# Norming and turning the rows of x tile by tile, and moving the first weight conversion, in the first stage of a hybrid RWKV-7 / attention / PEER layer

## What was changed

Each tile of x is now normed by itself: after its Square, VectorE takes the mean and the reciprocal of that tile, ScalarE the square root, VectorE scales the tile, and TensorE turns it (the loop over tiles is now the outer one). ScalarE takes the root of a tile before the Square of the next. A Sqrt on a column that VectorE has set to one stands ahead of everything on ScalarE. The high part of slab 0 is written after the copy of bank 0 and no longer before it. On VectorE the four norms now stand ahead of the two operations on the parameters.

```diff
@@ -449,11 +449,12 @@
         @block.tensor
         def _(pe):
             pe.wait_ge(S["con"], 16)
-            pe.wait_ge(S["xn"], NT)
-            for k in range(KD):
-                for t in range(NT):
+            for t in range(NT):
+                pe.wait_ge(S["xn"], t + 1)
+                for k in range(KD):
                     last = pe.transpose(ps[:, k, t * P:(t + 1) * P], m.xin[:, t, k * P:(k + 1) * P], m.ident)
-                last.then_inc(S["hT_ps"], 1)
+                    if t == NT - 1:
+                        last.then_inc(S["hT_ps"], 1)
             def free(n):
 
                 if n >= 2:
@@ -530,16 +531,18 @@
 
         @block.scalar
         def _(act):
+            act.wait_ge(S["one"], 1)
+            act.activation(m.stat[:, 12:13], m.stat[:, 12:13], ACT.Sqrt)
             for t in range(NT):
                 act.wait_ge(S[f"x_in{t}"], 16)
                 act.activation(m.xsq, m.xin[:, t, :], ACT.Square, accum_out=m.stat[:, t:t + 1]).then_inc(S["ss"], 1)
-                act.wait_ge(S["ss"], t + 1)
+                act.wait_ge(S["var"], t + 1)
+                act.activation(m.stat[:, 4 + t:5 + t], m.stat[:, 4 + t:5 + t], ACT.Sqrt).then_inc(S["rstd"], 1)
             high = lambda n: high_part(act, S, slabs, m.w_hi_mix, n, 0)
-            act.wait_ge(S["var"], 1)
-            act.activation(m.stat[:, 4:8], m.stat[:, 4:8], ACT.Sqrt).then_inc(S["rstd"], 1)
-            high(0)
             act.wait_ge(S["par"], 16)
             for k in range(KD):
+                if k == 1:
+                    high(0)
                 if k == 4:
                     high(1)
                 act.wait_ge(S["hT_ps"], k + 1)
@@ -549,7 +552,7 @@
             for t in range(2):
                 act.wait_ge(S["ss"], NT + t)
                 act.activation(m.hid0, m.memx[:, t, :], ACT.Square, accum_out=m.stat[:, 56 + t:57 + t]).then_inc(S["ss"], 1)
-            act.wait_ge(S["var"], 2)
+            act.wait_ge(S["var"], NT + 1)
             act.activation(m.stat[:, 58:60], m.stat[:, 58:60], ACT.Sqrt).then_inc(S["rstd"], 1)
             for n in range(proj_act):
                 act.wait_ge(S["proj_ps"], n + 1)
@@ -601,17 +604,18 @@
         @block.vector
         def _(dve):
             link = chain(dve, S["dve_mix"])
-            dve.wait_ge(S["ss"], NT)
-            link(dve.tensor_scalar(m.stat[:, 8:12], m.stat[:, 0:4], 1.0 / D, RMS_EPS, ALU.mult, ALU.add))
-            dve.reciprocal(m.stat[:, 4:8], m.stat[:, 8:12]).then_inc(S["var"], 1)
+            dve.memset(m.stat[:, 12:13], 1.0).then_inc(S["one"], 1)
+            for t in range(NT):
+                dve.wait_ge(S["ss"], t + 1)
+                link(dve.tensor_scalar(m.stat[:, 8 + t:9 + t], m.stat[:, t:t + 1], 1.0 / D, RMS_EPS, ALU.mult, ALU.add))
+                dve.reciprocal(m.stat[:, 4 + t:5 + t], m.stat[:, 8 + t:9 + t]).then_inc(S["var"], 1)
+                dve.wait_ge(S["rstd"], t + 1)
+                dve.tensor_scalar(m.xin[:, t, :], m.xin[:, t, :], m.stat[:, 4 + t:5 + t], None,
+                                  ALU.mult).then_inc(S["xn"], 1)
             dve.wait_ge(S["par"], 16)
             dve.tensor_scalar(m.par[:, C_OMU:C_OMU + 14], m.par[:, C_MU:C_MU + 14], -1.0, 1.0, ALU.mult, ALU.add)
             dve.tensor_scalar(m.par[:, C_OKA:C_OKA + 4], m.par[:, C_KA:C_KA + 4], -1.0, 1.0, ALU.mult,
                               ALU.add).then_inc(S["par2"], 1)
-            dve.wait_ge(S["rstd"], 1)
-            for t in range(NT):
-                dve.tensor_scalar(m.xin[:, t, :], m.xin[:, t, :], m.stat[:, 4 + t:5 + t], None,
-                                  ALU.mult).then_inc(S["xn"], 1)
             for k in range(KD):
                 dve.wait_ge(S["hT_a"], k + 1)
                 dve.scalar_tensor_tensor(m.hT[1][k], ps[:, k, :], m.par[:, C_GMIX + k:C_GMIX + k + 1],
@@ -621,7 +625,7 @@
             dve.wait_ge(S["ss"], NT + 2)
             link(dve.tensor_scalar(m.stat[:, 60:62], m.stat[:, 56:58], 1.0 / D, RMS_EPS, ALU.mult, ALU.add))
             dve.reciprocal(m.stat[:, 58:60], m.stat[:, 60:62]).then_inc(S["var"], 1)
-            dve.wait_ge(S["rstd"], 2)
+            dve.wait_ge(S["rstd"], NT + 1)
             for t in range(2):
                 dve.tensor_scalar(m.memx[:, t, :], m.memx[:, t, :], m.stat[:, 58 + t:59 + t], None, ALU.mult)
             parts = [0]
@@ -2620,7 +2624,7 @@
 
 
 MIX_SIGNALS = (
-    "w_hi w_lo vs_ps vs zeros mem_in x_in0 x_in1 x_in2 x_in3 con par par2 bias pad ss var rstd xn hT_ps hT_a hT_d proj_ps proj_a proj_d part lg_ps "
+    "one w_hi w_lo vs_ps vs zeros mem_in x_in0 x_in1 x_in2 x_in3 con par par2 bias pad ss var rstd xn hT_ps hT_a hT_d proj_ps proj_a proj_d part lg_ps "
     "lg_free negm exps probs pt_ps pt pv_ps pv dve_mix")
 RWKV_SIGNALS = (
     "w_hi w_lo km_ps vm_ps memT_ps memT_a memT_d km vm lora_in lora_ps lora_out kk_raw kk2 nrm_ps nrm scan lprev eprev eneg epos kk_n bon_in bon_ps bon tok_in tok_ps "
```

## What the kernel has to compute

```python
def rmsnorm(x, g):
    y = x * lax.rsqrt(jnp.mean(x * x, axis=-1, keepdims=True) + RMS_EPS)
    return y * g

def reference(x, mem, ...):              # x (1, 512, 1024), mem (1, 256, 1024), float32
    proj = rmsnorm(x, g_mix) @ w_in      # w_in (1024, 2464)
    ya = rwkv7_group(proj[..., :1696] mixed with the previous token, ...)
    yb = swa_group(proj[..., 1696:], sinks, bias)
    x = x + concat([ya, yb]) @ w_out
    x = x + mem_xattn(rmsnorm(x, g_mem), rmsnorm(mem, g_memkv), w_mq, w_mkv, w_mo)
    x = x + peer(rmsnorm(x, g_ffn), w_pq, sub_keys, expert_u, expert_v)   # 16 of 16384 experts a head
    return rmsnorm(x, g_final)
```

## Where the time went without the edit

| | us |
|---|---|
| median of 3 runs | 1903.71 |
| lowest, highest run | 1900.93, 1909.46 |
| profiled execution, its own time | 1903.59 |
| its span in the trace | 1901.8 |
| TensorE matmul busy | 1384.4 (73%) |
| VectorE busy | 1228.1 (65%) |
| GpSimd busy | 830.5 (44%) |
| ScalarE busy | 580.2 (31%) |

### Profiler output for the unedited kernel

How to read it: one execution, slowest core, us unless ns; L and a number is a source line. 1 busy time by engine, 2 the same in 40 slices (tenths; PEclk the granted TensorE clock), 3 DMA queues, 4 the chain that set the end, 5 groups by cost and what they waited for, 6 DMA issues and landing times.

```text
span 1901.8 us, 23268 instructions
## 1 busy us (share of the span) xinstructions
PE 1384.4 (73%) x8452; PEld 721.3 (38%) x8452; DVE 1228.1 (65%) x2650; ACT 580.2 (31%) x1420; POOL 830.5 (44%) x653
## 2 busy tenths in 40 slices
PE   6998869678577787786978747666666676765554
PEld 5775758577344443232543213222222122221110
DVE  2232883333788897757677665877776767777754
ACT  5335523333133333213243221223222222222212
POOL 4322422242356455344444444454445445445451
PEclk9999989889898889898999868788878878787787
DMA  5111342253999999999999999999999999999996
GB/s 213 68 67 45 111 157 79 87 194 107 381 420 420 419 418 419 392 421 421 420 421 420 422 347 416 420 404 422 419 416 418 413 418 410 417 417 412 415 417 260
DMA packets 101202, 635.34 MB, mean 334 GB/s; under 512 B 10944, under 2 KB 18880, under 8 KB 29024
## 3 DMA queue, kind: packets, MB, share of 16 engines
q0 software_dynamic: 73728, 536.90, 68.6%
q1 hardware_dynamic: 27360, 96.95, 14.0%
HBM read 619.00 MB, written 10.62 MB: 331 GB/s over the span
## 4 chain that ended last, share of the span: by engine, by line
DMA 41%; PE 17%; DVE 9%; POOL 5%; issue 4%; ACT 3%; DVEq 1%; POOLq 0%; SPq 0%; ACTq 0%
DMA arena<-experts,arena 40%; PE ps L1942 10%; DVE arena L2598 5%; POOL arena L1869 4%; ACT arena L2362 1%; PE ps L1897 1%; DVE arena L2454 1%; PE ps L379 1%; PE ps L381 1%; PE ps L380 1%; PE ps L2129 1%; DVEq L2387 1%; PE ps L1957 1%; ACT arena L2355 1%; PE ps L1238 0%
## 5 line engine op out<-in xcount | busy, mean ns | idle before, releaser
L1942 PE MATMUL ps<-arena 128*64 128x512 f32 x2048 | 637.6, 754 | 407.3 <-ACT arena L2362 364.4
L1869 POOL DMA_INDIRECT arena<-experts,arena x512 | 585.3, 1143 | 742.2 <-PE ps L1942 623.6
L2598 DVE CUSTOM_DVE_ANT_0 arena<-arena 128x1024 f32<-128x1024 f32 x512 | 652.0, 1279 | 338.4 <-DMA arena<-experts,arena 321.8
L1942 PEld LDWEIGHTS ps<-arena 128*64 128x64 f32 x2048 | 147.4, 158 | 757.0 <-ACT arena L2362 549.3
L2355 ACT ACTIVATE arena<-arena 128x2 f32<-128x2 f32 x256 | 52.1, 203 | 880.3 <-DVE arena L2598 880.2
L1897 PE MATMUL ps<-arena 128*128 128x256 f32 x480 | 156.5, 440 | 0.6 <-DMA arena<-w_pq 0.6
L2362 ACT ACTIVATE arena<-arena 128x64 f32<-128x64 f32 x512 | 150.2, 340 | 9.5 <-ACT arena L2355 0.8
L1897 PEld LDWEIGHTS ps<-arena 128*128 128x128 f32 x480 | 87.9, 208 | 102.0 <-issue 93.3
L372 POOL TENSOR_TENSOR w_lo<-slab,w_hi_mix 128x2048 fp32r<-128x2048 f32 (+1 forms) x10 | 46.5, 4645 | 91.9 <-ACT w_hi_mix L363 91.9
L372 POOL TENSOR_TENSOR w_lo<-slab,w_hi_mem 128x2048 fp32r<-128x2048 f32 x11 | 50.3, 4579 | 80.9 <-ACT w_hi_mem L363 80.9
L1881 POOL TENSOR_TENSOR arena<-arena 128x512 f32<-128x512 f32 x64 | 71.2, 1112 | 1.2
(11 more groups left out here) (369 smaller groups left out, 2038.6 us busy)
## 6 DMA issues: line engine op xcount, KB each, us to landing
arena<-w_pq SPq DMA_DIRECT2D x32, 512.0 KB, 8.1
slab<-w_in SPq DMA_DIRECT2D x9, 1024.0 KB, 4.8
arena<-experts,arena POOLq DMA_INDIRECT x512, 13.4
tile_spill<-arena SPq DMA_DIRECT2D x22, 256.0 KB, 3.9
slab<-w_mk SPq DMA_DIRECT2D x4, 1024.0 KB, 4.9
slab<-w_mv SPq DMA_DIRECT2D x4, 1024.0 KB, 4.7
slab<-w_out SPq DMA_DIRECT2D x4, 1024.0 KB, 4.8
slab<-w_mq SPq DMA_DIRECT2D x4, 1024.0 KB, 4.8
```

The source lines that it names most:

```text
L1869: pool.indirect_dma_start(m.ring[g % slots], None, dram["experts"], bass.IndirectOffsetOnAxis(ap=m.idx[n % 2][:, c:c + 1], axis=0)).then_i ...
L1942: last = pe.matmul(ps[W * j:W * (j + 1), ACC + half, :], m.spot[b % 2][:, i, :], m.ring[(TOPK * n + GATHERS * b + i) % slots][:, D + 512 * ...
L2598: last = dve.tensor_tensor_reduce(u, u, m.hrep[t][c % ROWS], 1.0, 0.0, ALU.mult, ALU.add, m.dot[n % 2][:, c:c + 1])
```

## Expected

TensorE was taken to bound the first 22 us, and gathers to fill the DMA engines from 480 us. 1903.7 us less 0.7 us for the earlier first projection gave 1903.0 us, range 1898 to 1908.

## Timing with the edit

The kernel needs nearly the same time, 0.33% more.

| | before | after |
|---|---|---|
| median of 20 runs, us | 1902.16 | 1909.07 |
| lowest, highest run, us | 1900.29, 1909.46 | 1904.66, 1914.18 |
| profiled execution, its own time, us | 1903.59 | 1907.23 |
| its span in the trace, us | 1901.8 | 1905.5 |

The ratio is 1.0033, with a 95% interval of 1.0026 to 1.0040: the change costs 5.0 to 7.6 us.

What follows compares the result with a forecast made beforehand.

Steps and rivals of the forecast that it cites:

- When the turned rows would be there: Start of the kernel: fourth tile normed by 12.9 us, all transposes on TensorE done by about 14.7 us, not 21.7.
- When the first projection would start: Start of the kernel: GpSimd's low part of slab 0 ends near 20.7 us, first projection matmul at about 20.8 us.
- The chain behind that copy: Slab 0 after the first copy: high part from about 14.2 to 16.1 us, then GpSimd's 4.55 us to near 20.7.
- The forecast gain of 0.7 us: First projection: of 7 us of earlier transposes 0.7 us is left, and travels on at most; later waits can absorb it.
- What an idle TensorE costs: TensorE between transposes done at 14.7 us and first matmul at 20.8 us; then no gap to 60 us.
- The size read from before: Start of the kernel before: transposes wait until 15.22 us, run 6.54 us, first projection matmul follows at 21.49 us.
- The way to slower by the late mem: First projections: late load of mem delays ScalarE's copy to near 31.7 us; with a few slips 1907 us; chance of slower 0.04.
- That the gathers pass the shift on: From 480 us: gathers fill the DMA engines (share 1.01), and the change touches none of their bytes.
- That one table load serves Sqrt and Square: ScalarE at the start: one load for Sqrt serves Square too, removing the second table load, 1.28 us at 10.80.

Runs made afterwards that it cites:

- a delay at full clock: The kernel before with 20 more transposes of bank 7 behind the 32 of x; ratio 1.0023 (1.0012 to 1.0033), 1907.72 against 1902.70 us.

## Looking back

### Why the prediction was wrong

The change slows the kernel by 0.33% (5.0 to 7.6 us), because writing the rounded high part of the first weight slab (slab 0) behind the copy of PSUM bank 0 makes the first projection wait for GpSimd's low part of that slab, and TensorE's clock falls to half in that wait. With that conversion alone put back ahead of the copy, and the tile-by-tile norms kept, the kernel took 1.0001 (0.9989 to 1.0014) of the time before (medians 1904.13 and 1902.70 us). In the two traces of each kernel the first projection starts 2.2 us later on average, and the first two projections take 2.8 us longer (14.1 and 14.0 us against 11.2): 14 matmuls at 0.427 in place of 0.227 us. By the second projection's end the shift is 5.1 us, and at the first gather 5.8 us. The conversion moved by itself, with norms and transposes as before, cost less, 1.0013 (1.0002 to 1.0024): TensorE then idled 2.05 us and not 6.48 us. So the loss goes away with the moved conversion, and is whole only together with the earlier transposes. How much of it is the clock is shown by the traces of the start alone, not by the times.

- **When the turned rows would be there: missed.** The prediction had the transposes follow the norm of each tile and end at 14.7 us. They started at 9.91 us, when the constants with the identity had landed, and ended at 16.1 us. The norms were quicker than forecast (the fourth root ended at 10.8 and not 12.2 us), and it was worth nothing, as they were not the last wait. Bank 0 was copied at 15.48 us, where the forecast start of the high part, 14.2 us, implies 13.6 us or so. No row of before shows a wait for the constants; the wait for the norms hid it.
- **When the first projection would start: missed, and on the wrong side.** The chain behind that copy was rightly named and sized: 1.9 us for the high part, 4.5 us for the low part. But it started 1.9 us later than forecast, so the first projection came at 22.6 us, not 20.8. The forecast gain of 0.7 us became 1.1 us of loss beside the first trace of before, and 3.1 us beside the second. With the conversion left where it was, the first projection started at 19.52 us, held by the low part of the slab: this, and not the 7 us by which the transposes were to come earlier, is the most that the norms tile by tile could have won, 2.0 us beside the first trace and nothing beside the second (19.54 us).
- **What an idle TensorE costs: left out, and the larger term.** By the prediction's own sum TensorE would stand idle from 14.7 to 20.8 us, and it priced the matmuls behind that at their old pace, with no reason given. The granted clock fell within the 6.48 us of idle from 1.00 to 0.50, that is from 2.4 to 1.2 GHz, and the matmuls paid 2.8 us. With 32 extra transposes in that wait the clock stayed at 1.00 and the second projection ended 2.8 us earlier (33.88 in place of 36.68 us). The Trainium skill, "TensorE: Matmul & The Clock Gate", Part 1 (The HAM clock gate), says that the array's clock follows how busy it has been, and halves after idle; the trace agrees, with 1.00 granted when the gap began and 0.50 when it ended. The Trainium skill, same page, section "Wait — 56ns, not 53.3ns?", gives a pitch of 426.7 ns for 512 columns in the cold state, and the 0.427 us of this trace is the same; the 215.7 ns that it gives for the warm state is a little under the 0.227 us seen here.
- **The size read from before: one trace for a value that moves.** The 32 transposes ran at 0.20 us each, where 32 more in the same stage took 0.114 us each. Their pace rises partway, at 18.0 us in one trace of before and not before 21.0 us in the other; by that most of them were made at the lower clock, though the granted clock reads 1.00 throughout. They made way for the first projection at 21.5 us in one trace and at 19.5 us in the other. The forecast took 21.5 us for the kernel's (its 21.49 us is the weight load of that matmul).
- **The way to slower by the late mem: real, but behind another wait.** The prediction held that a later load of mem would delay ScalarE's copy of the first projection to 31.7 us, when the third projection wants its bank, and gave 1907 us for it. The copy ended at 33.8 us, but in the changed kernel the half-clocked matmuls hid it, as the third projection began at 36.7 us; that 1907 us lies near the measured 1909.07 us is luck. With 32 extra transposes that kept the clock up, the third projection waited 0.88 us for the copy behind the norm of mem. That kernel still took 1.0026 (1.0014 to 1.0038), so the clock and the lateness don't simply add: taking the clock's 2.8 us away gave only 1.7 us by 60 us, 0.7 us at the first gather, and no difference that the times resolve.
- **That the gathers pass the shift on: right.** The stage from the first gather to the end took between 1411.0 and 1413.7 us in all traces.
- **That one table load serves Sqrt and Square: right.** The load at 10.80 us is gone. It bought nothing, as the first projection then waited for the low part of slab 0 and not for the norms.

What stays open: the traces show 4.8 us at the end and the times 5.0 to 7.6 us, and between 113 and 490 us an execution wins or loses some us by where the clock falls. Behind the same 2.19 us of idle near 115 us the clock fell in one execution of the kernel before and not in another, and that alone put them 2.8 us further apart. Whether a late start makes that worse on average was not settled: a delay at full clock, whose first projection started at 22.7 us, took 1.0023 (1.0012 to 1.0033), which is 2.3 to 6.3 us; against the first trace of before its start was 1.2 us late, outside that, and against the second 3.2 us, within it. Its interval also overlaps that of the changed kernel, though its clock never fell at the start, so the times alone don't tell the clock's part of the loss from plain lateness.

### What to carry to other kernels

Before moving work ahead of a wait, list all that the consumer needs, loads too: the wait shown in a trace hides the one that comes just before it. Making one of a matmul's inputs ready earlier while the other gets later cost twice here: 2.2 us for the lateness and 2.8 us for the clock that TensorE lost in the gap. For an effect of a few us take two traces of each kernel, as one event in the trace of before (the end of the transposes) lay 2 us apart between two executions.

### What the runs showed of the hardware

- The length of an idle gap alone did not tell whether the clock falls. In a gap of 2.90 us it fell (6 matmuls at half clock); behind one of 2.05 us it fell 0.4 us after the matmuls had begun again (7 of them at 0.427 us); in and behind one of 3.01 us, after 32 extra transposes, it stayed up. Behind the same gap of 2.19 us in two executions of one kernel it fell in one alone.
- At the start of the program the granted clock reads 1.00 before TensorE has done anything, while transposes of 128 columns come every 0.20 us; the same operation comes every 0.114 us a little later, and the reading is 1.00 in both stretches. Durations are the safer sign there.
